# A decoder layer with product-key experts: four merged columns, size-limited gathers, and experts picked by three instructions

**Profile.** The page is one execution under the profiler, slowest core; times in us unless marked ns, Lnnn a source line. Parts: engine busy times, 40 slices in busy tenths (PEclk is TensorE's granted clock), DMA queues, the critical chain, the costliest instruction groups (busy, mean ns, idle before and its releaser), DMA issues.

```text
span 216.3 us, 3931 instructions; the slowest of 8 cores (213.1 to 216.3 us)
## 1 busy us (share of the span) xinstructions
PE 135.2 (63%) x1504; PEld 96.4 (45%) x1504; DVE 126.9 (59%) x444; ACT 66.2 (31%) x165; POOL 60.7 (28%) x77
## 2 busy tenths in 40 slices
PE   5799989999999998788584081006600000178672
PEld 4699969888868785685362040002200000022120
DVE  0199886748884534621229748999978798610001
ACT  2673288766863652311314222030000000000000
POOL 5000007000000000000007785856646566571000
PEclk9999999999999999999999755555575555555998
DMA  5999999999999999999999999999999999999721
GB/s 138 257 321 330 323 332 327 336 332 332 320 332 339 323 338 318 314 355 327 338 321 327 314 327 335 333 317 304 302 311 305 321 344 333 327 309 320 297 109 30
DMA packets 13874, 66.08 MB, mean 305 GB/s; under 512 B 2739, under 2 KB 2995, under 8 KB 8736
## 3 DMA queue, kind: packets, MB, share of 16 engines
q1 hardware_dynamic: 5696, 37.00, 52.4%
q0 software_dynamic: 8064, 28.77, 40.9%
q10 hardware_dynamic: 96, 0.07, 0.1%
HBM read 70.48 MB, written 0.13 MB: 326 GB/s over the span
## 4 chain that ended last, share of the span: by engine, by line
DMA 52%; PE 19%; DVE 7%; POOL 6%; issue 6%; ACT 5%; SPq 2%; DVEq 0%; POOLq 0%; ACTq 0%
DMA spare_room<-uv_rows,weighed_i 21%; DMA room<-weights 18%; DMA room<-uv_rows,expert_i 13%; PE ps L510 8%; PE ps L522 3%; POOL spare_room L485 3%; ACT w_hi L904 3%; POOL room L480 2%; PE ps L601 2%; PE ps L535 1%; PE ps L583 1%; SPq L401 1%; PE ps L624 1%; PE ps L668 1%; ACT room L883 1%
## 5 line engine op out<-in xcount | busy, mean ns | idle before, releaser
L837 PE MATMUL ps<-room,k_memt 128*32 128x256 f32 x192 | 18.7, 509 | 55.1 <-DMA room<-uv_rows,weighed_i 36.8
L837 PEld LDWEIGHTS ps<-room,k_memt 128*32 128x32 f32 x192 | 6.0, 132 | 67.7 <-DVE k_memt L1504 52.6
L480 POOL DMA_INDIRECT room<-uv_rows,expert_i x8 | 7.7, 966 | 78.1 <-DVE expert_i L1450 75.6
L1482 DVE SCALAR_TENSOR_TENSOR room<-room,ps 128x1024 f32<-128x1024 f32 x20 | 24.1, 1218 | 5.3 <-DMA room<-uv_rows,expert_i 5.0
L601 PE MATMUL ps<-room,turned 128*32 128x256 f32 x192 | 13.3, 423 | 10.6 <-DMA room<-weights 10.4
L492 POOL DMA_INDIRECT room<-uv_rows,weighed_i x16 | 15.8, 990 | 10.2 <-DMA spare_room<-uv_rows,expert_i 2.9
L1151 DVE TENSOR_TENSOR ring_lo<-room,w_hi 128x2048 fp32r<-128x2048 f32 x6 | 13.7, 2289 | 4.6 <-ACT w_hi L904 4.5
L1099 ACT ACTIVATE acts<-dots,root_of 128x4 f32<-128x4 f32 (+1 forms) x9 | 2.7, 299 | 42.6 <-DVE room L1482 23.9
L522 PE MATMUL ps<-stage,x_room 128*128 128x256 f32 x64 | 14.2, 381 | 0.0
L1528 DVE TENSOR_TENSOR mem_rows<-mem_rows,ps 64x256 f32<-64x256 f32 x1 | 0.4, 414 | 23.1 <-PE ps L837 23.1
L601 PEld LDWEIGHTS ps<-room,turned 128*32 128x32 f32 x192 | 6.6, 119 | 15.6 <-issue 12.7
(11 more groups left out here) (247 smaller groups left out, 296.5 us busy)
## 6 DMA issues: line engine op xcount, KB each, us to landing
room<-weights SPq DMA_DIRECT2D x31, 1024.0 KB, 18.8
room<-weights SPq DMA_DIRECT2D x2, 512.0 KB, 10.0
mem_rows<-mem SPq DMA_DIRECT2D x1, 1024.0 KB, 25.8
stage<-keys SPq DMA_DIRECT2D x1, 1024.0 KB, 11.1
x_room<-first_x SPq DMA_DIRECT2D x1, 608.0 KB, 6.0
x_room<-late_x SPq DMA_DIRECT2D x1, 512.0 KB, 7.5
room<-uv_rows,expert_i POOLq DMA_INDIRECT x20, 29.4
room<-uv_rows,weighed_i POOLq DMA_INDIRECT x16, 24.3
```

What stands on the lines that cost most here:

```text
L480: pool.indirect_dma_start(out=gathered[home], out_offset=None, in_=uv_rows, in_offset=bass.IndirectOffsetOnAxis(ap=picked, axis=0),).then_ ...
L837: ins = pe.matmul(ps[q * OWN:(q + 1) * OWN, EXPERT_BANK, 0:FQ], spread[:, j, :], v_homes[j][:, q * FQ:(q + 1) * FQ], start=(j == 0), stop= ...
L1482: dve.scalar_tensor_tensor(row, row, 1.0, x_rep, ALU.mult, ALU.mult, accum_out=dots[:, j:j + 1]).then_inc(dots_done, 1)
```

**Timings so far.**

| what | value |
|---|---|
| time, median of 3 (lowest, highest) | 216.6 us (216.45, 217.2) |
| the profiled execution's own time | 218.19 us |
| its span, slowest core (core 5) | 216.3 us |
| spans of the 8 cores | 213.1 to 216.3 us |
| TensorE busy | 135.2 us (63%) |
| VectorE busy | 126.9 us (59%) |
| ScalarE busy | 66.2 us (31%) |
| GpSimd busy | 60.7 us (28%) |
| bytes moved by DMA | 66.08 MB, mean 305 GB/s |
| chain that ended last | DMA 52%, PE 19%, DVE 7%, POOL 6% |

**Computes.**

```python
def block(xc):                      # 128 tokens; D = 1024, 8 heads, 128 keys, top 16
    q = (xc @ w_q).reshape(128, 8, 2, 128)
    sc = jnp.einsum('thpc,hpnc->thpn', q, sub_keys).astype(jnp.float32)
    top_s, top_i = lax.top_k(sc, 16)
    cand_s = top_s[:, :, 0, :, None] + top_s[:, :, 1, None, :]
    cand_i = top_i[:, :, 0, :, None] * 128 + top_i[:, :, 1, None, :]
    best_s, best_pos = lax.top_k(cand_s.reshape(128, 8, 256), 16)
    experts = jnp.take_along_axis(cand_i.reshape(128, 8, 256), best_pos, axis=-1)
    g = jax.nn.softmax(best_s, axis=-1)
    ue, ve = jnp.take(u, experts, axis=0), jnp.take(v, experts, axis=0)
    act = jax.nn.gelu(jnp.einsum('td,thkd->thk', xc, ue), approximate=False)
    return jnp.einsum('thk,thkd->td', g * act, ve)
```

**Change tried.**

`MERGED` goes from 8 to 4, so columns 4 to 7 fetch u first and v later, and the homes of the rows and the list of gathers (60 in place of 56) follow from it. The groups in which experts are made ready become 0, 1 to 3, 4 to 7, 8 to 15, 16 to 23 and 24 to 31. A new function holds the first choice's gathers to a size of eight row-columns under way, where a merged column counts as two. The experts of a group are picked by three instructions over all of them (compare, multiply, sum) in place of one instruction for each. One dot product, not two, stands ahead of the second choice.

```diff
@@ -89,11 +89,11 @@
 
 SPANS = [(j, j + GROUP) for j in range(0, COLS - GROUP, GROUP)] + [(j, j + 2) for j in range(COLS - GROUP, COLS, 2)]
 SPAN_OF = {j: m for m, (first, last) in enumerate(SPANS) for j in range(first, last)}
-MERGED = 8
+MERGED = 4
 GATHERS = [("uv", j) for j in range(MERGED)]
 GATHERS += [(table, j) for table in ("u", "v") for j in range(MERGED, COLS)]
 
-PICKED = [0, 1, 2] + list(range(GROUP, COLS + 1, GROUP))
+PICKED = [0, 1, 4, 8, 16, 24, 32]
 
 EXPERTS = NKEY * NKEY
 ABSENT = 4.0 * EXPERTS
@@ -101,7 +101,17 @@
 FIRST_SLOTS = 4
 GSLOTS = FIRST_SLOTS + WSLOTS
 
+BURDEN, UNDER_WAY = {"uv": 2, "u": 1}, 8
 DONE_SEMS = 19
+SECOND = GATHERS.index(("u", TOPK))
+
+
+def must_have_landed(n):
+
+    first = max(n - DONE_SEMS + 1, 0)
+    while n < SECOND and sum(BURDEN[table] for table, _ in GATHERS[first:n + 1]) > UNDER_WAY:
+        first += 1
+    return first - 1
 
 
 
@@ -473,8 +483,8 @@
                         pool.wait_ge(dots_done, last_dot(V_HOMES[j]) + 1)
                 if (table != "v" and before < 0 or table == "v" and V_HOMES[j] is None) and FIRST_SLOTS <= home < GSLOTS:
                     pool.wait_ge(w_used, NW - WSLOTS + home - FIRST_SLOTS + 1)
-                if n >= DONE_SEMS:
-                    landed(pool, *GATHERS[n - DONE_SEMS])
+                if must_have_landed(n) >= 0:
+                    landed(pool, *GATHERS[must_have_landed(n)])
                 picked = expert_i[:, j // TOPK, j % TOPK:j % TOPK + 1].bitcast(U32)
                 if table == "uv":
                     pool.indirect_dma_start(
@@ -1423,11 +1433,12 @@
                     if first == 0 or (half, eight) != (first // TOPK, first % TOPK // 8):
                         continue
                     group = slice(first % TOPK, first % TOPK + last - first)
-                    for k in range(group.start, group.stop):
-                        step.on(dve.scalar_tensor_tensor(match[:, k, 0:n], iota_cand[:, 0:n], best_at[:, half, k:k + 1],
-                                                         cand_id[:, half, 0:n], ALU.is_equal, ALU.mult,
-                                                         accum_out=expert[:, half, k:k + 1]))
-                    settle()
+                    these = match[:, group, 0:n]
+                    shape = [P, last - first, n]
+                    chain(dve.tensor_tensor(these, iota_cand[:, 0:n].unsqueeze(1).broadcast_to(shape),
+                                            best_at[:, half, group].unsqueeze(2).broadcast_to(shape), ALU.is_equal))
+                    chain(dve.tensor_tensor(these, these, cand_id[:, half, 0:n].unsqueeze(1).broadcast_to(shape), ALU.mult))
+                    chain(dve.tensor_reduce(expert[:, half, group], these, AX, ALU.add))
                     if first < MERGED:
                         dve.tensor_copy(expert_i[:, half, group], expert[:, half, group]).then_inc(experts_ready, 1)
                         continue
@@ -1513,9 +1524,8 @@
             dve.wait_ge(rep_turned, 1)
             dve.wait_ge(groups_ready, 1)
             dot(0)
-            dot(1)
             choose(1)
-            dot_group(0, skipped=2)
+            dot_group(0, skipped=1)
             finish_gates(0)
             finish_gates(1)
             for m in range(1, len(SPANS)):
```

**Predicted.** The prediction took the bytes moved by the DMA engines to bound the kernel from 113 us on. Fewer v bytes saved 2.3 us and the other parts lay off the path: 216.6 - 2.3 = 214.3 us, range 211.6 to 217.0 us.

**Effect.** Run time went up by 2.1%.

| | kernel before | changed kernel |
|---|---|---|
| time, median of 4 (lowest, highest) | 216.9 us (216.45, 217.78) | 221.38 us (219.91, 222.59) |
| profiled execution, its own time | 218.19 us | 222.59 us |
| its spans by core | 213.1 to 216.3 us | 209.4 to 219.6 us |

The ratio of the times is 1.0214, with a 95% interval of 1.0164 to 1.0264: the changed kernel is 2% slower. In the other executions core 1 or 3 ended last, at 218 to 220 us.

What follows compares the result with a forecast made beforehand.

Steps and rivals of the forecast that it cites:

- That DMA bounds the part from 113 us on: From the choice of experts at 113 us to the end, DMA engines bound the kernel, with share 0.97 to 1.01 up to 190 us.
- The bytes: Columns 4 to 7 fetch v after their activation: about 174 rows or 0.71 MB fall away, worth 2.2 to 2.3 us.
- The size limit keeps the DMA engines fed: First choice's gathers: eight row-columns under way still leave 4.2 MB, some 13 us of work, so the limit lies off the path.
- The picks: Choice of experts: about 0.2 us each one by one; three wide instructions cost about as much over 54 candidates, less over 20.
- The four more gathers are covered by the backlog: GpSimd issues 60 gathers instead of 56, some 5 us more, hidden as the last is issued at 194.5 and lands at 212.3 us.
- The named way to end slower: Cap delays first gathers, four extra issues push the last gather 5 us later, still taking 18 us: 219.3 us; slower outcomes 0.14.
- TensorE adds only 0.7 us behind the last: End of the chain of waits: after the last gather TensorE has only 0.7 us of work left.

**Why the prediction was wrong.**

Predicted were 214.3 us with a range of 211.6 to 217.0 us; measured were 221.4 us, 2.1% above the kernel before.

The main cause: on one die of the chip TensorE stops again and again while gathers are in flight, its v columns pile up, and it works them off behind the gathers; in the changed kernel that heap is larger. On the four cores of that die the gathers were over 3.0 us earlier on average than before, but TensorE then still worked for 5.1 to 9.3 us, where before it had been 1.1 to 4.4 us; on the other four cores it was 1.0 to 1.3 us in both kernels. With four merged columns instead of eight, the v rows of four more columns come at the end, where before TensorE had added them up by 168 us. On core 1 of the kernel before TensorE had 102 matmuls left when its last stop ended at 203.0 us, 7.6 us of work; on core 1 of the changed kernel 142 at 204.3 us, 10.1 us of work, after a stretch of 16 us in which it did ten. On core 3 it was 135 and 167, four columns more. The stops also leave the clock at half when the heap starts: core 1 of the changed kernel did 24 matmuls from 206 to 208 us at 0.50 of the clock, and 44 from 210 to 212 us at the full clock.

Two runs bear on the cause. With nothing but the number of merged columns changed from eight to four in the kernel before, the time was already 221.9 us, against 217.3 us on that chip. With half of the matmuls over v left out, the changed kernel fell from 220.2 to 216.4 us, all of it on the stopping die (median core 215.7 to 211.6 us, the other die 208.8 to 209.1 us), while the same cut gave the kernel before 1.1 us on its stopping die. A column takes TensorE as long with half its matmuls (0.63 us against 0.64 us), so that run doesn't price the heap as such: fewer columns were left in it, on core 3 11 instead of 21, and the gathers were over 1.6 us earlier on average. It shows that TensorE's matmuls on that die cost the time; how much of it is the heap and how much later gathers is not shown.

The clock isn't what sets the dies apart. In one execution of the changed kernel core 3 was granted 0.81 of the full clock on average and took 219.6 us, while core 5, on the other die, was granted 0.80 and took 211.2 us.

Point by point:

- That DMA bounds the part from 113 us on: right on the die without stops. There the changed kernel's median core ends 2.1 us earlier (208.8 against 210.9 us), and with the four merged columns alone 2.0 us earlier (210.2 against 212.2 us). The prediction said 2.3 us.
- The bytes: about 0.71 MB were to fall away, 0.90 MB did on core 5. Part of the error is a misread row: 8,064 packets were taken for 8,064 rows. There are 56 gathers, and 56 x 144 = 8,064, that is 128 rows and 16 packets more for each. The Trainium skill, "DMA: Bandwidth & Descriptors", section "Why a DMA increments its semaphore by 16 and not by 1", says that on GpSimd's path all 16 engines post an increment whatever the shape; the trace agrees, as 60 gathers now show 60 x 144 = 8,640 packets. Read so, the 28.77 MB are 7,024 rows of 4 KB out of 8,192 (32 u and 32 v columns of 128), and the missing 1,168 are 38% of the 3,072 v rows that could be skipped, not 34%. That gives 0.80 MB.
- The size limit keeps the DMA engines fed: right, on core 6 of the changed kernel their share is 1.00 in each stretch of 10 us from 120 to 150 us. But the limit and the picks were put at nothing. With the limit and the new picks alone, at eight merged columns, the time was 220.3 us, ratio 1.014 (1.002 to 1.026), and 3.8 us were lost on the stopping die, where TensorE worked for 3.9 to 8.7 us behind the last gather. So the heap also grows when no v column is moved to the end. Which of the two costs this was not tried, and why it does so stays open.
- The picks: eight experts over 54 candidates took 2.0 us one by one (120.7 to 122.7 us on core 5 of the kernel before) and 1.9 us in three instructions (117.4 to 119.3 us on core 1 of the changed kernel), as forecast.
- The four more gathers are covered by the backlog: right on three cores of the stopping die. Cores 0, 1 and 2 issued their last one 2.4, 0.1 and 0.7 us later, and it was over 5.0, 1.1 and 6.2 us earlier. The named way to end slower, a last gather 5 us later, is not what happened there. Core 3 did issue its last one late, at 206.2 instead of 199.6 us, and it was over 0.4 us later than before, but TensorE was in its heap by then.
- The step that failed: "TensorE adds only 0.7 us behind the last". It was read from core 5 alone, the slowest of the kernel before, which lies on the die without stops. On core 1 of the same execution the chain ends with 102 matmuls over 7.6 us, 4.4 us of them behind the last gather. In the changed kernel it was 5.1 to 9.3 us on the stopping die, and still 1.0 to 1.3 us on the other. The page of one core was taken for all eight; the other cores' chains were in the same trace.

A smaller part of the loss remains with half the sums. With them left out of both kernels the changed one is still 1.1 us behind on the stopping die, while it is 1.3 us ahead on the other. The stops also sit between the dots, the gelu and the list of v rows to fetch, and DMA runs short there: on core 1 its share was 0.94 from 180 to 190 us, 0.96 from 190 to 195 us and 0.93 from 195 to 200 us, against 1.02, 0.95 and 0.99 before. That these are the 1.1 us is not shown.

What makes the engines stop isn't settled. It was one die of the chip in each of the eight traces, not the same one on each chip. Instruction loading doesn't set it apart: core 1 with stops and core 6 without both have 11 instruction packets in one queue and 5 in another. The traces of the stopping cores also hold fewer landings of DMA (935 to 1,009 on cores 0 to 3, 1,610 to 1,628 on cores 4 to 7 of the changed kernel), so the recording itself may have a part in it; no run here shows that it has or hasn't.

**What to carry to other kernels.**

Read the end of the chain on every core, or at least on one core of each die, before you say what a change in bytes is worth: a saving on the transfers is worth little on a core where another engine works off a heap behind the last transfer. Work that an engine can do early, such as the merged columns here, is a reserve against such pauses, and moving it behind the bulk of the transfers spends that reserve. And when an experiment leaves out half of an engine's instructions, read what one unit of work takes with and without them before you call the work halved. When a change gains on one half of the chip and the slowest core gets slower, compare the halves first.

**What the runs showed of the hardware.**

- On one die ScalarE, VectorE and TensorE can stop with nothing in the trace that they wait for: ScalarE for 6.5 us, VectorE for 3.9 us, TensorE for 2.3 us at a time on core 1 of the changed kernel. The stops lie in the stage of the gathers, from about 120 us on, and not in the stage of plain loads before 110 us. On the other die of the same execution there are none. VectorE's long instructions (1.2 us each) run on back to back meanwhile. What causes them, and whether they are there without the recording, isn't known.
- In the kernel before these stops cost little: on either chip the median cores of the two dies lie within 0.7 us of each other (212.2 and 212.2, 211.6 and 210.9 us). With four merged columns they lie 6 to 8 us apart, and with eight under the size limit and the new picks 4.3 us.
- A gather of 128 rows shows 144 packets, whether it fetches 4 KB or 8 KB a row, and also where 38% of the rows are left out by their index.
- A column of v takes TensorE 0.64 us with all four quarters of the row and 0.63 us with two of them, both at full clock.
